# An unread square root ahead of the norms' roots in a two-block transformer kernel

**Trace summary.** One profiled execution on the slowest core, in us unless ns is written; L12 is line 12 of the kernel. 1 busy time (PEld: TensorE's weight loads), 2 busy tenths in 40 slices (PEclk: granted clock), 3 DMA queues, 4 the chain that ended last, 5 costly groups with the idle time before them and its releaser, 6 DMA issues.

```text
span 3708.1 us, 45259 instructions
## 1 busy us (share of the span) xinstructions
PE 3425.5 (92%) x16528; PEld 2802.7 (76%) x16528; DVE 2104.3 (57%) x2898; ACT 1268.1 (34%) x1816; POOL 0.2 (0%) x4
## 2 busy tenths in 40 slices
PE   6999999998999999998999999469999898889997
PEld 4888988776778877876878887257888765678886
DVE  7767876664565555655565557764335323453335
ACT  5554443554222223354222223222222324432221
POOL 0000000000000000000000000000000000000000
PEclk8999999999999999999999999679999895589998
DMA  6554542323222222222222222112223220013221
GB/s 216 188 190 148 184 143 86 119 97 102 85 91 96 96 88 89 79 80 80 91 85 96 96 96 68 34 46 84 98 97 103 68 74 6 1 53 101 96 97 68
DMA packets 98583, 353.69 MB, mean 95 GB/s; under 512 B 10641, under 2 KB 11793, under 8 KB 98450
## 3 DMA queue, kind: packets, MB, share of 16 engines
q1 hardware_dynamic: 98160, 350.82, 28.5%
q10 hardware_dynamic: 290, 1.05, 0.1%
HBM read 349.73 MB, written 2.10 MB: 95 GB/s over the span
## 4 chain that ended last, share of the span: by engine, by line
PE 84%; DVE 10%; ACT 3%; issue 1%; DMA 1%; DVEq 0%; ACTq 0%; SPq 0%
PE ring L1251 23%; PE ring L1252 22%; PE ring L1253 22%; PE ring L1500 2%; PE bank L1251 2%; PE bank L1253 2%; PE bank L1252 2%; PE bank L1292 2%; DVE z L2398 1%; DVE w_lo L1919 1%; ACT w_hi L680 1%; DVE scr L1962 1%; DVE h_lo L1968 1%; PE bank L1757 1%; PE ring L1529 1%
## 5 line engine op out<-in xcount | busy, mean ns | idle before, releaser
L1251 PE MATMUL ring<-h_hi,w_hi 128*128 128x512 f32 (+1 forms) x2888 | 1088.6, 377 | 58.8 <-DVE h_lo L1968 30.4
L1919 DVE TENSOR_TENSOR w_lo<-raw,w_hi 128x1024 fp32r<-128x1024 f32 x658 | 803.6, 1225 | 521.8 <-ACT w_hi L680 499.6
L1252 PE MATMUL ring<-h_lo,w_hi 128*128 128x512 f32 (+1 forms) x2888 | 1073.2, 372 | 0.0
L1253 PE MATMUL ring<-h_hi,w_lo 128*128 128x512 f32 (+1 forms) x2888 | 1072.0, 371 | 0.0
L680 ACT ACTIVATE w_hi<-raw 128x1024 fp32r<-128x1024 f32 x658 | 693.1, 1056 | 812.4 <-PE ring L1253 728.1
L1251 PEld LDWEIGHTS ring<-h_hi,w_hi 128*128 128x128 f32 x2888 | 554.5, 192 | 182.4 <-issue 55.6
L1253 PEld LDWEIGHTS ring<-h_hi,w_lo 128*128 128x128 f32 x2888 | 555.6, 192 | 92.3
L1252 PEld LDWEIGHTS ring<-h_lo,w_hi 128*128 128x128 f32 x2888 | 557.0, 193 | 84.4
L1251 PE MATMUL ring<-y_hi,w_hi 128*128 128x512 f32 (+1 forms) x1328 | 488.7, 368 | 33.7 <-DVE y_lo L1935 26.2
L1252 PE MATMUL ring<-y_lo,w_hi 128*128 128x512 f32 (+1 forms) x1328 | 485.7, 366 | 0.0
L1253 PE MATMUL ring<-y_hi,w_lo 128*128 128x512 f32 (+1 forms) x1328 | 485.4, 366 | 0.0
(11 more groups left out here) (286 smaller groups left out, 3340.2 us busy)
## 6 DMA issues: line engine op xcount, KB each, us to landing
raw<-ws SPq DMA_DIRECT2D x658, 512.0 KB, 3.3
x<-x_t SPq DMA_DIRECT2D x1, 2048.0 KB, 14.6
out_t<-x SPq DMA_DIRECT2D x1, 2048.0 KB, 7.3
xc<-ctx_t SPq DMA_DIRECT2D x1, 1024.0 KB, 9.7
z<-ropes ACTq DMA_DIRECT2D x2, 512.0 KB, 3.5
mat<-mats SPq DMA_DIRECT2D x1, 320.0 KB, 4.4
vec<-vecs SPq DMA_DIRECT2D x1, 216.5 KB, 2.6
xc<-bv ACTq DMA_DIRECT2D x1, 4.0 KB
```

The costliest lines, as they stand in the source:

```text
L1251: nc.tensor.matmul(o, a_hi, b_hi, start=start, stop=False)
L1252: nc.tensor.matmul(o, a_hi, b_lo, start=False, stop=False)
L1253: return nc.tensor.matmul(o, a_lo, b_hi, start=False, stop=stop)
L1919: nc.vector.tensor_tensor(w_lo[:, u, :], raw[:, u, :], f(w_hi[:, u, :]), ALU.subtract).then_inc(w_ready, 1)
```

**Old kernel.**

- time, median of 3 runs (lowest to highest): 3707.84 us (3703.87 to 3711.55)
- profiled execution: its own time, and span: 3709.84 us, 3708.1 us
- TensorE matmul busy: 3425.5 us (92%)
- VectorE busy: 2104.3 us (57%)
- ScalarE busy: 1268.1 us (34%)
- mean granted clock of TensorE, full speed being 1: 0.927
- chain that ended last, by engine: TensorE 84%, VectorE 10%, ScalarE 3%

**Reference program.**

```python
def rms_norm(x, g):
    xf = x.astype(jnp.float32)
    y = xf * lax.rsqrt(jnp.mean(xf * xf, axis=-1, keepdims=True) + EPS)
    return (y * g.astype(jnp.float32)).astype(x.dtype)

# first block, each layer and stream
        x = x + gt1 * merge_branches(z, y_conv, y_four, y_attn,
                                     w_conv_out[l], w_four_out[l], w_attn_out[l], w_o[l])
        x = x + gt2 * sq_relu_mlp(modulate(x, g_norm2[l], sh2, sc2), w_ff1[l], w_ff2[l])
...
# second block, each layer
        x = x + _rmsnorm(h, post_mix_g[layer])
        h = _swiglu(_rmsnorm(x, pre_ffn_g[layer]), ffn_w_gate[layer], ffn_w_up[layer], ffn_w_down[layer])
        x = x + _rmsnorm(h, post_ffn_g[layer])
...
# inside the mLSTM mixer
    h = h * lax.rsqrt(jnp.mean(h * h, axis=-1, keepdims=True) + EPS)
```

**Modification.** A function `root_table` takes the square root of the column `eps` into a column that nothing reads. It is called in three functions: at the start of `post_norm` (four executions), in `norm` with `part` ahead of both waits (three executions: the context and the main stream of layer 0, the main stream of layer 1), and once at the end of `mlstm` ahead of its wait. The real roots, their waits and their operands are untouched.

```diff
+        unused_root = sb("unused_root", [P, 1])
...
+            def root_table():
+                nc.scalar.activation(unused_root[:, :], eps[:, 0:1], ACT.Sqrt)
+
...
             def post_norm(first):
+                root_table()
                 act.wait_ge(ss_ready, C.next(ss_ready))
                 column_roots(SEQ)
...
                 C.next(s_pv, 4 * N_HEADS)
+                root_table()
                 act.wait_ge(s_total, N_HEADS)
                 nc.scalar.activation(small[:, 32:64], bank[1][:, 0:32], ACT.Sqrt, scale=1.0 / P)\
                     .then_inc(root_ready, 1)
...
             def norm(layer, stream, first, part):
                 T, src, s = length(stream), x_of(stream), int(stream == "ctx")
+                if part:
+                    root_table()
                 begun(first)
```

**Forecast.** TensorE's products bound the kernel nearly everywhere, and at norms a serial chain through VectorE, TensorE and ScalarE. Three loads of 1.28 us leave it: 3707.84 - 3.84 = 3704.0 us, range 3699.5 to 3708.0.

**Outcome.** Change in run time: -0.22%.

The changed kernel takes 3699.51 us (median of 16 runs, 3695.1 to 3702.15) against 3706.36 us of the kernel before in runs alongside (median of 16, 3703.45 to 3712.36). The ratio is 0.9978, with a 95% interval of 0.9970 to 0.9986: faster by 0.22%, about 8 us (5 to 11 us by the interval; the means of the runs differ by 8.15 us, the medians by 6.85 us). The three table loads alone are 3.85 us.

A forecast was written before the change was run, and what follows sets the result against it.

The forecast's parts named there:

- a load of the root's table stands on the path: At the first block's three second norms, an early unread root takes 1.28 us each off the path, 3.84 us in all.
- the other five unread roots win nothing: At the post norms and the mLSTM's end, the unread roots fall into idle time, cost nothing and add no load.
- The strongest way to the slower side: Unread roots in ScalarE's way with own loads at all eight places: 12.3 us, or 3720 us; chance of slower 0.03.
- the sum of 3.84 us: Three table loads of 1.28 us leave the path at the second norms: 3704.0 us, a gain of 0.10%.
- The clock term: Behind the three norms' loads the granted clock is 0.61; shorter stops may spare up to about 1 us each, range only.
- the spread of the runs: For the whole kernel, the forecast gain of 0.10% was called about as large as this spread and inside the 0.2% bound.

**Why the prediction was wrong.**

**What was right.** The prediction said that at the three second norms of the first block a load of the root's table stands on the path, that an unread root ahead of both waits pulls each into ScalarE's idle time, and that each is worth 1.28 us. The traces bear it out: at the main stream's second norm of layer 0 the chain ran through a load of 1.28 us from 1011.99 us on; in the changed kernel the load starts at 1004.77 us, 8 us ahead of the roots, which follow the sum by 0.08 us. Over ten traces (of the two kernels and of eight variants of them, five with the loads on the path and five with them early), the three norms were shorter with early loads by 1.42, 1.48 and 1.28 us, 4.2 us in all. The Trainium skill ("ScalarE: Activation LUTs", section on what ACT_TABLE_LOAD costs) gives about 1283 ns for the load, the same for every table set, and 2.66 us for a switch with the drain that it adds. Every load in these traces took 1283 ns; of a drain nothing shows at this norm, as the roots started 0.01 us behind the load and the three norms gained 1.28 to 1.48 us each.

That the other five unread roots win nothing is borne out too: with those five alone the ratio to the kernel before was 0.9997 (0.9988 to 1.0006). The strongest way to the slower side, eight loads in ScalarE's way, did not come: of the eight unread roots six have a load ahead of them, each with 2.8 us or more of idle time behind the unread root, and the changed kernel has no more loads than the kernel before (34 in each trace).

**The step that failed.** The granted clock stood at nothing in the sum and was counted only in the range, as at most 1 us at each of the three norms, with no row that priced it; the sum of 3.84 us was called the same within 0.2%. The clock term was put at the wrong place and sized too small. At the main stream's norm of layer 0 the clock gave back 0.13 us: the granted clock of the four microseconds behind the sum went from 0.61 to 0.64, and the spread over the partitions from 2.09 to 1.96 us. Over the ten traces all that the three norms gave beyond the loads' 3.85 us is some 0.35 us. But the whole gain is about 8 us (ratio 0.9978, 0.9970 to 0.9986), so some 4 us (1 to 7 us by that interval) arise outside the norms, in stages that the change does not touch. The measured 3699.51 us lies just inside the stated range, 3699.5 to 3708.0 us, but by luck, since the range's lower part was meant for the clock at the norms, and the kernel before took 3706.36 us in the runs alongside and not 3707.84 us. The prediction also called its gain of 3.84 us about as large as the spread of the runs; the three runs before spread over 7.68 us, twice that.

**The main cause, and what shows it.** The loads' place on the path is the cause of the gain: with the unread root in those three norms alone the ratio was 0.9974 (0.9964 to 0.9985), and with an unread exponential in its place, so that the load falls back behind the sum and all else stays, it was 0.9994 (0.9985 to 1.0003). About half of it is the loads' own 3.85 us. The other half goes with the granted clock of TensorE in other stages: its mean over the runs was 0.931 in the changed kernel and 0.930 with the unread roots in the three norms alone, against 0.927 to 0.928 of the kernel before in the runs alongside the experiments, and the instructions of those stages are the same. The stages moved by some microseconds, and the same stops were met by other stretches at half clock. The largest difference is in the mLSTM's value product, where TensorE stops for 3.74 us between two halves while ScalarE and VectorE take the first half out of its banks. The stop is the same in all traces; where the clock was still full at the stop's end, half clock followed for 17 to 20 us, and where it fell within the stop, the stretch at half clock was 7 us long. The time between the same two VectorE instructions around this stop, with the loads on the path or early, and the length of the half-clock stretch, in us:

| loads | the changed place or addition | between the two instructions | half-clock stretch |
|---|---|---|---|
| on the path | the kernel before | 114.55 | 17.1 |
| on the path | unread roots in the other five places only | 114.41 | 17.1 |
| on the path | unread exponential in the three norms | 114.55 | 17.1 |
| on the path | pause of 3.13 us in a later norm | 114.53 | 17.1 |
| on the path | second half of the value product summed into other banks | 109.08 | 6.8 |
| early | the changed kernel | 109.07 | 6.8 |
| early | unread roots in the three norms only | 109.31 | 6.8 |
| early | second half of the value product summed into other banks | 109.31 | 6.8 |
| early | pause of 3.69 us in a later norm | 109.17 | 6.8 |
| early | pause of 0.95 us in a later norm | 114.57 | 20.5 |

The means of the two groups differ by 3.1 us here, though each group has one trace of the other kind. They differ by 2.2 us more between layer 1's first norm and the middle of its attention (about 1376 to 1758 us), and there the ten traces divide without exception: 380.75 to 382.15 us with the loads on the path, 31 to 36 us of it at half clock, against 379.45 to 379.93 us with early loads, 26 to 27 us of it at half clock. The spans of the two groups differ by 7.7 us, so the remaining stages took back some 1.8 us.

That this half does not arise at the norms is shown by these stages. That it can be lost again far behind them is only suggested: a pause of 0.95 us that was added to the changed kernel at a later norm brought the ratio from 0.9978 to 0.9991 (0.9982 to 1.0000), about 5 us for 0.95 us of pause, with the long stretch back in its trace, while a pause of 3.69 us at the same place cost no more (0.9992, 0.9983 to 1.0001). The difference of about 5 us is uncertain between 0.4 and 9 us, so that a cost of the short pause's own length is not excluded.

**What stays open.** How the clock's share divides over the stages on average: ten traces show one execution each, and the value product's 5.4 us is there in some and not in others of either kind. Executions of the same instructions differ by as much: ahead of the two pauses, where the program is that of the changed kernel, the traced executions were already 5.1 us behind the changed kernel's trace, and the one with the short pause was the slowest of its eleven (3710.21 us, median 3706.19 us). The kernel before alone took 3703.45 to 3712.36 us in its 16 runs. So it is not shown that a given kernel always has the long or the short stretch. My attempt to take its stop away left the stop in place, and a pause of 3.13 us in the kernel before, meant to bring the short stretch, did not bring it and cost its own length (1.0008, 0.9999 to 1.0017). So the surplus is shown to follow from the early loads here; that a small pause takes most of it back is possible, within wide intervals; that another kernel would get one from the same change is not shown.

**What to carry to other kernels.**

Where the chain of waits runs through a table load behind a wait, an unread operation of the same table ahead of that wait takes the load off the path, if the engine is idle there for longer than the load's 1.28 us and the unread operation's 0.20 us; look first which loads are on the chain, as here those at three places were, and the other five places showed no gain. In a kernel with many stops of TensorE a change can be worth more than it removes, here about 8 us for 3.85 us, because later stops meet the granted clock differently: give the forecast a range for that, on both sides, and before the rest is credited to the change, put an inert twin in its place, as the unread exponential was here, and trace more than one execution.

**What was not expected of the hardware.**

The same stop of 3.74 us, with the same work on both sides, went with a stretch of 6.8 us or of 17 to 20 us at 1.2 GHz, and behind the stop TensorE was busy throughout (5.96 to 6.00 of 6.00 us in the windows). In all ten traces the short stretch went with a clock that had fallen within the stop (0.77 to 0.84 in the window of the stop), the long one with a clock still at 1.00 when the stop ended. The Trainium skill ("TensorE: Matmul & The Clock Gate", Part 1 on the clock gate) says that the number of slow matmuls at a kernel's start varies from run to run of the same kernel. No kernel was traced twice here; between kernels with the same instructions in this stage, the two cases differ by 5.4 us.
